# Sharing 32 one-hot groups over 20 TensorE rows instead of 21, and four operations of the last token tile taken out of the tail behind its dots

## The chip, the cores and the metric

One Trainium2 chip, one of its cores. The metric is the time of the program on the device in microseconds, the median of several runs; lower is better.

## The reference

Two transformer blocks in float32 on 256 tokens of width 2048. The change lies in the last part of the second, a retrieval of single-neuron experts (`peer_ffn`). For each token, 8 heads pick 16 experts each, so that there are 128 picks; an expert number is 128 * a + b from two keys a and b of 128 each.

```python
def chunk(args):                                  # 128 tokens, 128 picks each
    xc, ic, wc = args
    a = jnp.einsum('td,ted->te', xc, expert_u[ic])       # one dot of 2048 per pick
    a = jax.nn.gelu(a, approximate=False) * wc           # coefficient of the pick
    return jnp.einsum('te,ted->td', a, expert_v[ic])     # weighted sum of rows of v
```

`expert_u` and `expert_v` have 16384 rows of 2048.

## The kernel before

One program with a stream of instructions per engine, ordered by hand and joined by semaphores; a `wait_ge` halts its engine until a count is reached. The 256 tokens are two tiles of 128 (`tk` 0 and 1), tokens on the partitions.

**The u stage.** A "row" n (0 to 255) is pick n % 128 of tile n // 128 for all its 128 tokens: one indirect DMA by GpSimd (POOL, L563) gathers 128 rows of `peer_u`, 8 KB each, 1 MB in all, into one of 8 slots (`u_slot`, in the buffers `aring` and `ring`). VectorE then takes the dot of each partition with its token (`dot(n)`, L2513). Every fifth row from 144 to 244 (`TURN_LATE`, 21 rows) is instead dotted by TensorE (`turn_and_dot(n)`): 16 transpositions into `M` (L1184), copied by ScalarE in two halves into `turned_row` (`keep_row`, L1629), 16 matmuls into `O` (L1194). The result is the diagonal, which VectorE reads some rows later (`read_diagonal`, L2523, behind the dot of row `READ_BEHIND[n]`, 8 rows later). A slot goes to the next row once its dot is done, or, for a TensorE row, once TensorE has transposed it: POOL waits for `row_turned`. The slots are dealt out in advance; row n + 11 gets that of TensorE row n for the rows 219 to 244, row 255 that of row 244. POOL issues the gathers strictly in the order of n. Between the dots VectorE does the top-k of the second tile (`pick_part`), the last part behind row 220; `gate_exp(1)` on ScalarE (an Exp, behind row `EXP_AT` = 222) and `share_picks` turn it into weights.

**The matrices.** The second half of the columns of v (1024 of 2048) isn't gathered; it is a dense product of a 128 x 16384 matrix of coefficients `mix[tk]` with v. `mix` is made in 32 groups g of four tokens each. For a group, the one-hot vectors of the picks' keys a ("far", times the coefficient) and b ("near") are built in `hot[tk]`, and TensorE multiplies them (`spread_coefs`, L1172) into `G[n % 2]`, which ScalarE copies to `mix` (`keep_mix`, L1619). For tile 0, ScalarE builds the one-hots itself (`one_hots`, L1605, L1610, L1613), and the groups are shared among the TensorE rows from 144 on by `spreads_after(n)`: behind row n on both engines. With 21 rows that gives one and two groups in turn, groups 28 and 29 behind row 239, and 30 and 31 behind row 244.

**The tail and the burst.** For tile 1, the keys of the picks are transposed into `G[0]` (`turn_picks(1)`, L1156) and copied to `kept` (`keep_picks`, L1587) once all of tile 0 is spread; the dots go through `dots_gelu(1)` (ScalarE, L1592), `coefficients(1)` (VectorE, L2529), `turn_coefs(1)` (TensorE, L1162) and `keep_coefs(1)` (ScalarE, L1596). Then comes the burst of 32 groups: VectorE marks the one-hots of a group (`one_hots(g)`, L2551, a different function from ScalarE's) and adds a v row, ScalarE weighs "far" (`weigh_hot`, L1669), TensorE spreads, ScalarE keeps.

**The v stage.** POOL gathers for each row its 128 half rows of `peer_v` (512 KB, L575) into 5, later 9 slots; VectorE adds them with their coefficient (`v_add`, L2538 and L2541). The first two gathers may go as soon as the last u gather is out; from the third on, POOL first waits until all TensorE rows are dotted. SP loads the other half of v in 64 blocks of 1 MB (L496), from when all dots are done; TensorE multiplies them by `mix` (L1231), 4 x 128 matmuls of 512 columns. Eight of the first v rows are added by TensorE (L1222).

Of the kernel before, what the change touches and what calls it, by code (L numbers as in the profile page):

```python
# [21 lines left out]
ACT = mybir.ActivationFunctionType  # L22
AX = mybir.AxisListType.X

P = 128
# [12 lines left out]
SEL = 16  # L38
NSLOT = HEADS * SEL
EARLY = 24  # L40
TURN_EARLY = range(26, 144, 4)
TURN_LATE = range(144, 246, 5)
FREE_BEHIND = 4
READ_BEHIND = {n: n + (6 if n in TURN_EARLY else 8) for n in [*TURN_EARLY, *TURN_LATE]}
EXP_AT = 222
VSLOTS = 5
LATE_SLOTS = 4
LATE_FROM = 104
# [159 lines left out]
def on_pe(n):  # L208

    return n in TURN_EARLY or n in TURN_LATE  # L210
# [5 lines left out]
def pe_rows_before(n):  # L216

    return sum(on_pe(m) for m in range(n))
# [24 lines left out]
for _n in range(2 * NSLOT):  # L243
    _last = {_s: max([_m for _m in range(_n) if V_SLOT[_m] == _s], default=-1)
             for _s in range(VSLOTS + (LATE_SLOTS if _n >= LATE_FROM else 0))}
    _slot = min(_last, key=lambda a: _last[a])
# [5 lines left out]
def build(nc, xT, ctxT, consts, conds, conds_by_row, vecs, weights, first, ada, keysT, wsT, bs, peer_u, v_rows, v_blocks, out):  # L252
    x_kept = nc.dram_tensor("x_kept", (P, 2 * D), F32).ap()
    with ExitStack() as ctx:
        def sb(name, shape, dt=F32):
            return ctx.enter_context(nc.sbuf_tensor(name, shape, dt))

        def sem(name):
            return ctx.enter_context(nc.semaphore(name))
# [17 lines left out]
        small = sb("small", [P, 192])  # L277
# [52 lines left out]
        eps = small[:, 8:9]  # L330
# [49 lines left out]

        def spreads_after(n):

            late = pe_rows_before(2 * NSLOT) - pe_rows_before(NSLOT + SEL)
            i = pe_rows_before(n) - pe_rows_before(NSLOT + SEL)
            return range(P // 4 * i // late, P // 4 * (i + 1) // late)

        def u_slot(n):
# [45 lines left out]
        u_in = [sem(f"u_in{s}") for s in range(9)]  # L433
        v_in = [sem(f"v_in{s}") for s in range(VSLOTS + LATE_SLOTS)]
        block_in = [sem(f"block_in{s}") for s in range(BSLOTS)]
# [5 lines left out]
        turned, turned_kept = sem("turned"), sem("turned_kept")  # L441
        hot_far, hot_near, hot_weighed = sem("hot_far"), sem("hot_near"), sem("hot_weighed")
        hot_marked = sem("hot_marked")
        spread, mix_in, block_used = sem("spread"), sem("mix_in"), sem("block_used")
# [134 lines left out]
        def _(pe):  # L579
# [570 lines left out]
            def turn_picks(tk):  # L1150

                pe.wait_ge(picked, HEADS * (tk + 1))
                if tk == 1:
                    pe.wait_ge(mix_in, P // 4)
                for s in range(2):
                    mm = nc.tensor.transpose(G[0][:, s * P:(s + 1) * P], chosen_at(s, tk), ident)  # L1156
                mm.then_inc(turned, 1)

            def turn_coefs(tk):

                pe.wait_ge(coef_ready, tk + 1)
                nc.tensor.transpose(G[1][:, 0:P], dots[:, 1, tk, :], ident).then_inc(turned, 1)  # L1162

            def spread_coefs(tk, g):

                pe.wait_ge(hot_weighed, tk * (P // 4) + g + 1)
                n = tk * (P // 4) + g
                if n >= 2:
                    pe.wait_ge(mix_in, n - 1)
                far, near = hot[tk][:, g % 2, 0, :], hot[tk][:, g % 2, 1, :]  # L1170
                for k in range(4):
                    mm = nc.tensor.matmul(G[n % 2][:, k * P:(k + 1) * P], lhsT=far[:, k * P:(k + 1) * P],  # L1172
                                          rhs=near[:, k * P:(k + 1) * P], start=True, stop=True)
                mm.then_inc(spread, 1)

            def turn_and_dot(n):

                k, tk = pe_rows_before(n), n // NSLOT
                pe.wait_ge(u_in[ROW_SLOT[n]], 16 * ROW_COUNT[n])
                for half in range(2):  # L1180
                    if k > 0:
                        pe.wait_ge(row_kept, 2 * k - 1 + half)
                    for j in range(8 * half, 8 * half + 8):
                        mm = nc.tensor.transpose(M[:, j * P:(j + 1) * P], u_slot(n)[:, j * P:(j + 1) * P], ident)  # L1184
                    mm.then_inc(row_turned, 1)
                if k >= 2:
                    pe.wait_ge(diag_read, k - 1)
                if n >= NSLOT + SEL:
                    pe.wait_ge(h_kept, 1)
                for j in range(DT):  # L1190
                    if j % 8 == 0:
                        pe.wait_ge(row_kept, 2 * k + 1 + j // 8)
                    tokens = h_late[:, j, :] if n >= NSLOT + SEL else h[:, j, tk * P:(tk + 1) * P]
                    mm = nc.tensor.matmul(O[k % 2][:, 0:P], lhsT=turned_row[:, j * P:(j + 1) * P], rhs=tokens,  # L1194
                                          start=(j == 0), stop=(j == DT - 1))
                mm.then_inc(row_dotted, 1)
# [10 lines left out]
            rows_on_pe(7 * SEL, NSLOT + SEL)  # L1207
            turn_coefs(0)
            for n in range(NSLOT + SEL, 2 * NSLOT):
                if on_pe(n):  # L1210
                    turn_and_dot(n)
                    for g in spreads_after(n):
                        spread_coefs(0, g)
            turn_picks(1)
            turn_coefs(1)
            def add_row(i, half):

# [51 lines left out]
        def _(act):  # L1269
# [315 lines left out]
            def keep_picks(tk):  # L1585
                act.wait_ge(turned, 2 * tk + 1)
                nc.scalar.activation(kept[:, tk * 256:(tk + 1) * 256], G[0][:, 0:256], ACT.Copy).then_inc(turned_kept, 1)  # L1587
# [29 lines left out]
            def keep_mix(tk, g):  # L1617
                act.wait_ge(spread, tk * (P // 4) + g + 1)
                nc.scalar.activation(mix[tk][:, :, 4 * g:4 * g + 4, :],  # L1619
                                     G[g % 2][:, :].rearrange("p (t a j) -> p a t j", t=4, a=P // FREED), ACT.Copy).then_inc(mix_in, 1)  # L1620

            def keep_row(n):

                k = pe_rows_before(n)
                for half in range(2):
                    act.wait_ge(row_turned, 2 * k + half + 1)
                    if half == 0 and k > 0:
                        act.wait_ge(row_dotted, k)
                    nc.scalar.activation(turned_row[:, half * 1024:(half + 1) * 1024], M[:, half * 1024:(half + 1) * 1024],  # L1629
                                         ACT.Copy).then_inc(row_kept, 1)  # L1630
# [18 lines left out]
            for n in range(NSLOT + SEL, 2 * NSLOT):  # L1649
                if on_pe(n):  # L1650
                    keep_row(n)
                    for g in spreads_after(n):
                        one_hots(g)
                        if g > 0:
                            keep_mix(0, g - 1)
                if n == EXP_AT:
                    gate_exp(1)
            keep_mix(0, P // 4 - 1)
            keep_picks(1)
            dots_gelu(1)  # L1660
            keep_coefs(1)

# [27 lines left out]
        def _(dve):  # L1690
# [521 lines left out]
            for n in range(DT):  # L2212
                g = n // 2
# [20 lines left out]
            for b in range(4):  # L2234
                dve.wait_ge(sgu_done, b + 1)
                mixed = sq[:, D + (b % 2) * 1024:D + (b % 2 + 1) * 1024]
                for j in range(4):
                    n, at = 4 * b + j, (b % 2) * 1024 + j * TOK
# [287 lines left out]
            def coefficients(tk):  # L2526

                dve.wait_ge(gelu_done, tk + 1)
                step(tt(dots[:, 1, tk, :], dots[:, 0, tk, :], gate_w[:, tk * P:(tk + 1) * P], ALU.mult), on=coef_ready)  # L2529
# [14 lines left out]
            def one_hots(g):  # L2544

                if g >= 2:
                    dve.wait_ge(spread, P // 4 + g - 1)
                both = hot[1][:, g % 2, :, :].rearrange("p s (k n) -> p s k n", k=4)
                where = kept[:, 256:512].rearrange("p (s n) -> p s n", s=2)[:, :, 4 * g:4 * g + 4]
                keys_of_all = C("iota_keys").unsqueeze(1).unsqueeze(1).to_broadcast([P, 2, 4, P])  # L2550
                V_.tensor_tensor(both, keys_of_all, where.unsqueeze(3).to_broadcast([P, 2, 4, P]),  # L2551
                                 ALU.is_equal).then_inc(hot_marked, 1)
# [5 lines left out]
            for n in range(2 * NSLOT):  # L2558
                if not on_pe(n):
                    dot(n)  # L2560
                for m in PE_ROWS:
                    if READ_BEHIND[m] == n:
                        read_diagonal(m)
                if parts < 8 * HEADS and (n % 2 == 1 if n < SEL else n % 4 == 0):
                    pick_part(parts)
                    parts += 1
                    if parts % (4 * HEADS) == 0:
                        shares[n + 12] = parts // (4 * HEADS) - 1
                if n in shares:
                    share_picks(shares[n])  # L2570
                if n == NSLOT + SEL - 1:
                    coefficients(0)
            coefficients(1)
            dve.wait_ge(turned_kept, 4)
            dve.wait_ge(mix_in, P // 4)
            in_burst = [n for n in range(P // 4 + len(V_ON_PE)) if n not in V_ON_PE]
            for g in range(P // 4):
                one_hots(g)
                v_add(in_burst[g])

            def finish_gathered(tk):
# [151 lines left out]
```

## Time and profile before

| | |
|---|---|
| median of 3 runs | 2933.18 us (2931.37 to 2935.08) |
| the profiled execution, its time | 2935.79 us |
| its span | 2934.0 us |
| granted TensorE clock, mean | 0.946 of full speed |
| TensorE matmul / weight load busy | 2651.9 / 2064.9 us |
| VectorE busy | 2158.4 us |
| ScalarE busy | 606.2 us |
| GpSimd busy | 887.7 us |
| DMA, mean rate over the span | 319 GB/s |

The span runs from the first to the last instruction of one execution; times of single instructions are counted from its start. Tile 1's part of the u stage ends near 2394 us, the burst near 2480, and the v stage reaches to the end. Busy times are sums over stages with different limits, so what a stage is bound by has to be read from that stage.

### The profile page before, as it was taken

The page shows a single profiled execution, that of the slowest core. Times are in us where ns is not written, and L with a number is a line of the kernel's source. Part 1 is how long each engine was busy: PE and PEld are TensorE (multiplying, and loading weights), DVE is VectorE, ACT ScalarE, POOL GpSimd, SP SyncE. Part 2 cuts the span into 40 slices and gives each one's busy share as a digit, 9 for nine tenths or more (in the row PEclk, how much of TensorE's full clock was granted, in tenths as well). Part 3 has the DMA queues.
Part 4 walks back from the last instruction along what each step waited for, and adds up shares of the span by engine and source line. Part 5 has one row for each costly group of instructions (what it writes and reads, how often), then busy time and mean ns, then how long its engine had stood idle before and what let it go on. Part 6 is the DMA issues. An engine that isn't in the chain of part 4 may idle for free.

```text
span 2934.0 us, 31045 instructions
## 1 busy us (share of the span) xinstructions
PE 2651.9 (90%) x11784; PEld 2064.9 (70%) x11784; DVE 2158.4 (74%) x2986; ACT 606.2 (21%) x1279; POOL 887.7 (30%) x712
## 2 busy tenths in 40 slices
PE   6999999999999999999999998776766758999997
PEld 5888778755587688578657687666666755666665
DVE  6787476687896747425677859999999878556667
ACT  1121240200100210112000121212377776000000
POOL 1100001000010100000000025777677656556664
PEclk8999999999999999999999999888877779999999
DMA  9954469779787743334878679999999988999998
GB/s 403 421 194 157 172 240 409 326 286 358 268 338 299 284 144 141 132 115 193 356 272 326 244 304 412 421 421 420 418 420 420 401 338 292 403 414 414 413 413 348
DMA packets 147736, 935.12 MB, mean 319 GB/s; under 512 B 16400, under 2 KB 16656, under 8 KB 53136
## 3 DMA queue, kind: packets, MB, share of 16 engines
q0 software_dynamic: 101376, 604.02, 51.5%
q1 hardware_dynamic: 44784, 320.66, 28.1%
q10 hardware_dynamic: 1440, 8.59, 0.7%
q8 instruction: 89, 1.46, 0.2%
q14 instruction: 47, 0.39, 0.0%
HBM read 929.02 MB, written 4.19 MB: 318 GB/s over the span
## 4 chain that ended last, share of the span: by engine, by line
PE 56%; DMA 20%; DVE 8%; ACT 6%; POOL 6%; issue 4%; DVEq 0%; SPq 0%; ACTq 0%
PE G L591 31%; PE M L916 7%; DMA mix<-v_rows,proj 5%; DMA aring<-ada 4%; DMA acc<-v_rows,proj 4%; PE B L916 3%; DMA vec<-peer_u,proj 3%; ACT vec L1605 2%; PE M L1184 2%; DMA proj<-v_rows,proj 2%; DVE vec L2541 2%; PE G L916 2%; POOL acc L575 2%; PE G L1172 2%; POOL aring L563 1%
## 5 line engine op out<-in xcount | busy, mean ns | idle before, releaser
L591 PE MATMUL G<-h,ring 128*128 128x256 f32 x3264 | 716.2, 380 | 0.5 <-ACT h L1320 0.2
L591 PEld LDWEIGHTS G<-h,ring 128*128 128x128 f32 x3264 | 617.1, 190 | 92.1 <-issue 7.8
L548 POOL DMA_DIRECT2D aring<-ada x176 | 93.1, 529 | 1473.9 <-DVE mods L1736 1425.3
L1736 DVE CUSTOM_DVE_ANT_0 aring<-aring,acc,vec 128x2048 f32<-128x2048 f32 x160 | 372.3, 2350 | 59.7 <-DMA aring<-ada 56.7
L591 PE MATMUL G<-proj,ring 128*128 128x256 f32 x1472 | 323.1, 381 | 2.1 <-DVE proj L2082 1.2
L591 PEld LDWEIGHTS G<-proj,ring 128*128 128x128 f32 x1472 | 280.6, 191 | 42.5 <-issue 3.2
L1231 PE MATMUL M<-sq,mix 128*128 128x512 f32 x688 | 301.4, 594 | 0.0
L563 POOL DMA_INDIRECT aring<-peer_u,proj x130 | 231.7, 1783 | 207.2 <-DVE dots L2513 87.6
L1231 PEld LDWEIGHTS M<-sq,mix 128*128 128x128 f32 x688 | 203.7, 297 | 89.2 <-ACT mix L1619 0.7
L2541 DVE SCALAR_TENSOR_TENSOR vec<-acc,dots,vec 128x1024 f32<-128x1024 f32 x149 | 191.5, 1285 | 96.2 <-DMA acc<-v_rows,proj 87.5
L2513 DVE CUSTOM_DVE_ANT_0 aring<-sq,aring 128x2048 f32<-128x2048 f32 x104 | 236.5, 2291 | 30.4 <-DMA aring<-peer_u,proj 19.8
L575 POOL DMA_INDIRECT acc<-v_rows,proj x151 | 195.2, 1293 | 120.3 <-DVE vec L2541 84.5
L563 POOL DMA_INDIRECT ring<-peer_u,proj x109 | 190.4, 1747 | 67.0 <-issue 33.6
L2513 DVE CUSTOM_DVE_ANT_0 ring<-sq,ring 128x2048 f32<-128x2048 f32 x84 | 191.1, 2290 | 6.0 <-DMA ring<-peer_u,proj 5.1
L1273 ACT ACTIVATE proj<-G 128x256 f32<-128x256 f32 (+1 forms) x122 | 47.0, 385 | 611.7 <-PE G L591 597.2
L1629 ACT ACTIVATE acc<-M 128x1024 f32<-128x1024 f32 x102 | 103.0, 1023 | 286.2 <-PE M L1184 278.6
L1231 PE MATMUL M<-proj,mix 128*128 128x512 f32 x336 | 148.0, 593 | 0.0
L1194 PE MATMUL B<-h,acc 128*128 128x128 f32 x960 | 127.2, 297 | 11.3 <-ACT acc L1629 11.3
L1194 PEld LDWEIGHTS B<-h,acc 128*128 128x128 f32 x960 | 125.2, 214 | 14.1 <-issue 14.0
L1172 PE MATMUL G<-vec 128*128 128x128 f32 x256 | 51.0, 360 | 89.1 <-ACT vec L1613 85.2
L1231 PEld LDWEIGHTS M<-proj,mix 128*128 128x128 f32 x336 | 99.7, 297 | 44.9 <-DMA proj<-v_blocks 0.7
L1184 PE MATMUL M<-cst,ring 128*128 128x128 f32 x400 | 75.5, 368 | 57.9 <-DMA ring<-peer_u,proj 57.9
(497 smaller groups left out, 3647.3 us busy)
## 6 DMA issues: line engine op xcount, KB each, us to landing
ring<-weights SPq DMA_DIRECT2D x219, 1024.0 KB, 5.0
aring<-ada POOLq DMA_DIRECT2D x176, 1024.0 KB, 8.8
sq<-v_blocks SPq DMA_DIRECT2D x43, 1024.0 KB
proj<-v_blocks SPq DMA_DIRECT2D x21, 1024.0 KB
ring<-first SPq DMA_DIRECT2D x16, 896.0 KB, 11.5
sq<-ada POOLq DMA_DIRECT2D x8, 1024.0 KB, 21.0
acc<-ada POOLq DMA_DIRECT2D x4, 1024.0 KB, 18.8
proj<-ada POOLq DMA_DIRECT2D x4, 1024.0 KB, 23.4
```

Of the source, the lines that this page charges most:

```text
L563: pool.indirect_dma_start(u_slot(n), None, peer_u, where).then_inc(u_in[ROW_SLOT[n]], 16)
L575: pool.indirect_dma_start(v_slots[V_SLOT[n]], None, v_rows, where).then_inc(v_in[V_SLOT[n]], 16)
L591: mm = nc.tensor.matmul(bank[:, 0:TOK], lhsT=ring[:, slot, weights_at + t * P:weights_at + (t + 1) * P], rhs=rhs[:, t, :], start=(t == ord ...
L916: mm = nc.tensor.matmul(banks[n], lhsT=tokens, rhs=columns, start=(k == 0), stop=(k == 7))
L1172: mm = nc.tensor.matmul(G[n % 2][:, k * P:(k + 1) * P], lhsT=far[:, k * P:(k + 1) * P], rhs=near[:, k * P:(k + 1) * P], start=True, stop=True)
L1184: mm = nc.tensor.transpose(M[:, j * P:(j + 1) * P], u_slot(n)[:, j * P:(j + 1) * P], ident)
L1194: mm = nc.tensor.matmul(O[k % 2][:, 0:P], lhsT=turned_row[:, j * P:(j + 1) * P], rhs=tokens, start=(j == 0), stop=(j == DT - 1))
L1231: mm = nc.tensor.matmul(M[:, tk * HALF + half * 512:tk * HALF + (half + 1) * 512], lhsT=mix[tk][:, j // FREED, :, j % FREED], rhs=blocks[j ...
L1629: nc.scalar.activation(turned_row[:, half * 1024:(half + 1) * 1024], M[:, half * 1024:(half + 1) * 1024], ACT.Copy).then_inc(row_kept, 1)
L1736: V_.tensor_tensor_reduce(out=tile, in0=tile, in1=vector, scale=1.0, scalar=bias, op0=ALU.mult, op1=ALU.add, accum_out=column).then_inc(ad ...
L2513: V_.tensor_tensor_reduce(out=u_slot(n), in0=sq[:, tk * D:(tk + 1) * D], in1=u_slot(n), scale=1.0, scalar=0.0, op0=ALU.mult, op1=ALU.add, ...
L2541: V_.scalar_tensor_tensor(out=y, in0=v_slots[V_SLOT[n]], scalar=c, in1=y, op0=ALU.mult, op1=ALU.add).then_inc(v_added, 1)
```

## The change

- `spreads_after` shares the 32 groups of tile 0 over the first 20 of the late TensorE rows: 30 and 31 now stand behind row 239, none behind row 244. The new order of the groups from row 219 on: 24 behind 219, 25 and 26 behind 224, 27 behind 229, 28 and 29 behind 234, 30 and 31 behind 239.
- The picks of tile 1 are transposed ahead of row 234 and copied at once; a group that writes the same bank (28) waits for the copy.
- The diagonal of row 244 is read behind row 255 instead of 252.
- Behind the Exp of tile 1, ScalarE does a Gelu on one column that nobody reads, which makes the Gelu's table load stand there.
- VectorE marks the one-hots of groups 0 and 1 of tile 1 behind rows 248 and 252, and no longer waits for the coefficients' copy before the burst.

```diff
@@ -42,7 +42,10 @@
 TURN_LATE = range(144, 246, 5)
 FREE_BEHIND = 4
 READ_BEHIND = {n: n + (6 if n in TURN_EARLY else 8) for n in [*TURN_EARLY, *TURN_LATE]}
+READ_BEHIND[TURN_LATE[-1]] = 2 * NSLOT - 1
 EXP_AT = 222
+PICKS_TURNED_AT = TURN_LATE[-3]
+MARKED_AT = {248: 0, 252: 1}
 VSLOTS = 5
 LATE_SLOTS = 4
 LATE_FROM = 104
@@ -380,8 +383,10 @@
 
         def spreads_after(n):
 
-            late = pe_rows_before(2 * NSLOT) - pe_rows_before(NSLOT + SEL)
+            late = len(TURN_LATE) - 1
             i = pe_rows_before(n) - pe_rows_before(NSLOT + SEL)
+            if i == late:
+                return range(0)
             return range(P // 4 * i // late, P // 4 * (i + 1) // late)
 
         def u_slot(n):
@@ -1151,7 +1156,7 @@
 
                 pe.wait_ge(picked, HEADS * (tk + 1))
                 if tk == 1:
-                    pe.wait_ge(mix_in, P // 4)
+                    pe.wait_ge(mix_in, spreads_after(PICKS_TURNED_AT)[0] - 1)
                 for s in range(2):
                     mm = nc.tensor.transpose(G[0][:, s * P:(s + 1) * P], chosen_at(s, tk), ident)
                 mm.then_inc(turned, 1)
@@ -1159,6 +1164,8 @@
             def turn_coefs(tk):
 
                 pe.wait_ge(coef_ready, tk + 1)
+                if tk == 1:
+                    pe.wait_ge(mix_in, P // 4)
                 nc.tensor.transpose(G[1][:, 0:P], dots[:, 1, tk, :], ident).then_inc(turned, 1)
 
             def spread_coefs(tk, g):
@@ -1167,6 +1174,8 @@
                 n = tk * (P // 4) + g
                 if n >= 2:
                     pe.wait_ge(mix_in, n - 1)
+                if n == spreads_after(PICKS_TURNED_AT)[0]:
+                    pe.wait_ge(turned_kept, 3)
                 far, near = hot[tk][:, g % 2, 0, :], hot[tk][:, g % 2, 1, :]
                 for k in range(4):
                     mm = nc.tensor.matmul(G[n % 2][:, k * P:(k + 1) * P], lhsT=far[:, k * P:(k + 1) * P],
@@ -1207,11 +1216,12 @@
             rows_on_pe(7 * SEL, NSLOT + SEL)
             turn_coefs(0)
             for n in range(NSLOT + SEL, 2 * NSLOT):
+                if n == PICKS_TURNED_AT:
+                    turn_picks(1)
                 if on_pe(n):
                     turn_and_dot(n)
                     for g in spreads_after(n):
                         spread_coefs(0, g)
-            turn_picks(1)
             turn_coefs(1)
             def add_row(i, half):
 
@@ -1653,10 +1663,13 @@
                         one_hots(g)
                         if g > 0:
                             keep_mix(0, g - 1)
+                    if n == TURN_LATE[-2]:
+                        keep_mix(0, P // 4 - 1)
                 if n == EXP_AT:
                     gate_exp(1)
-            keep_mix(0, P // 4 - 1)
-            keep_picks(1)
+                    nc.scalar.activation(small[:, 10:11], eps, ACT.Gelu)
+                if n == PICKS_TURNED_AT - 1:
+                    keep_picks(1)
             dots_gelu(1)
             keep_coefs(1)
 
@@ -2570,12 +2583,15 @@
                     share_picks(shares[n])
                 if n == NSLOT + SEL - 1:
                     coefficients(0)
+                if n in MARKED_AT:
+                    dve.wait_ge(turned_kept, 3)
+                    one_hots(MARKED_AT[n])
             coefficients(1)
-            dve.wait_ge(turned_kept, 4)
             dve.wait_ge(mix_in, P // 4)
             in_burst = [n for n in range(P // 4 + len(V_ON_PE)) if n not in V_ON_PE]
             for g in range(P // 4):
-                one_hots(g)
+                if g >= len(MARKED_AT):
+                    one_hots(g)
                 v_add(in_burst[g])
 
             def finish_gathered(tk):
```

## Rows read from the trace of the kernel before

**Rows 1.** Windows: busy time of each engine, granted clock, DMA share, GB/s.

```profile
core 0: us, PE busy (x) PEld busy (x) DVE busy (x) ACT busy (x) POOL busy (x), PEclk, DMA share, GB/s
2240.00:2300.00 60.00, 39.16 (x250) 37.52 (x250) 57.68 (x103) 45.09 (x107) 43.24 (x25) 0.73 1.01 413
...
2394.00:2404.00 10.00, 3.21 (x11) 2.26 (x11) 2.96 (x6) 5.14 (x13) 1.31 (x2) 0.50 0.86 312
...
2600.00:2700.00 100.00, 100.00 (x234) 69.23 (x234) 60.70 (x49) 0.00 (x0) 62.77 (x50) 1.00 1.02 413
...
2360.00:2370.00 10.00, 7.84 (x69) 7.44 (x68) 7.17 (x8) 8.29 (x21) 7.19 (x6) 1.00 0.99 378
```

**Rows 2.** The chain that ended last: start, duration, engine, tile, line.

```profile
2121.63 3.31 PE M L1184 x16
...
2176.17 3.21 PE M L1184 x16
...
2192.69 3.43 PE M L1184 x16
...
2203.35 3.27 PE M L1184 x16
...
2380.15 3.43 PE M L1184 x16
```

**Rows 3.** Timeline of ScalarE, 2325 to 2405.

```profile
2328.43 0.31 ACT L1583 ACTIVATE proj<-proj 128x128 f32<-128x128 f32 x1
2330.51 1.02 ACT L1629 ACTIVATE acc<-M 128x1024 f32<-128x1024 f32 x1 [1.77 <-PE M L1184]
...
2343.37 2.43 ACT L1605 ACTIVATE vec<-cst 128x128 f32<-128x128 f32 x8
...
2348.68 2.43 ACT L1605 ACTIVATE vec<-cst 128x128 f32<-128x128 f32 x8
...
2398.76 1.28 ACT L1592 ACT_TABLE_LOAD   x1
2400.05 0.31 ACT L1592 ACTIVATE dots<-dots 128x128 f32<-128x128 f32 x1
...
2402.94 1.28 ACT L1669 ACTIVATE proj<-proj,cst 128x128 f32<-128x128 f32 x4 [1.41 <-DVE proj L2551]
```

**Rows 4.** Timeline of POOL, 2358 to 2386: the last u gathers.

```profile
2358.19 1.36 POOL L563 DMA_INDIRECT aring<-peer_u,proj  x1 [6.09 <-PE M L1184]
...
2383.83 1.73 POOL L563 DMA_INDIRECT aring<-peer_u,proj  x1 [5.73 <-PE M L1184]
```

**Rows 5.** Timeline of VectorE, 2364 to 2403.

```profile
2364.87 2.29 DVE L2513 CUSTOM_DVE_ANT_0 aring<-sq,aring 128x2048 f32<-128x2048 f32 x1 [0.21 <-DMA aring<-peer_u,proj]
...
2387.35 0.29 DVE L2523 CUSTOM_DVE_ANT_0 att<-B,cst 128x128 f32<-128x128 f32 x1 [2.59 <-PE B L1194]
2387.57 0.08 DVE L2523 DVE_READ_ACCUMULATOR2_ANT dots<- 128x1 f32 x1
...
2391.99 2.29 DVE L2513 CUSTOM_DVE_ANT_0 aring<-sq,aring 128x2048 f32<-128x2048 f32 x1
...
2401.62 1.23 DVE L2551 TENSOR_TENSOR proj<-cst 128x1024 f32<-128x1024 f32 x1 [0.93 <-ACT cst L1596]
2402.76 0.75 DVE L2538 TENSOR_SCALAR vec<-acc,dots 128x1024 f32<-128x1024 f32 x1
```

**Rows 6.** Timeline of TensorE, 2364 to 2408.

```profile
2364.88 1.91 PE L1184 MATMUL M<-cst,ring 128*128 128x128 f32 x16
...
2383.35 3.96 PE L1194 MATMUL B<-sq,acc 128*128 128x128 f32 x32
...
2397.66 0.66 PE L1156 MATMUL G<-cst,seeds 128*128 128x128 f32 x2 [0.78 <-ACT mix L1619]
...
2404.32 3.65 PE L1172 MATMUL G<-proj 128*128 128x128 f32 x16 [3.10 <-issue]
```

**Rows 7.** Timeline of SP's DMA queue, 2380 to 2480.

```profile
2394.31 0.80 SPq L496 DMA_DIRECT2D sq<-v_blocks  x2
```

## The prediction

> **What bounds the kernel now.** I read the windows first, to see which engine is full in which stretch; then the chain that ended last, for the order that sets the pace around the edited lines; then the timelines of the five engines over the last 60 us ahead of the v stage, where all edits but one act.
>
> The reader is to see three things. In the u stage the DMA engines are full (share 1.01, 413 GB/s) and VectorE works 57.68 of 60 us; in the v stage TensorE works 100.00 of 100 us and the DMA engines are full again (1.02) [rows 1]. Between them lies a pause: in the 10 us from 2394 VectorE works 2.96 us [rows 1]. The edit aims at that pause, which is the serial tail last dot, Gelu, product, transposition, one-hots, first spread.
>
> The chain holds the second thing. From 2121.63 on, TensorE's transpositions of a u row (L1184) follow one another through ScalarE's one-hots with no DMA among them, up to row 244's at 2380.15 [rows 2]. A row and its groups run in series: TensorE transposes, ScalarE keeps the two halves and builds the one-hots of each group (L1605, L1610, L1613), TensorE spreads them, and only then comes the next row, since the code puts `spread_coefs` ahead of the next `turn_and_dot`. One group from row to row costs 10.66 us, two cost 16.52 [rows 2]: a group is worth 5.86 us of this chain. Of ScalarE's own time it is 5.31 us, from 2343.37 to 2348.68 [rows 3].
>
> The third: row 255, the last, goes to the slot of row 244, so its gather waits until TensorE has transposed row 244. POOL issues it at 2383.83, after idling 5.73 us for just that (M L1184) [rows 4]; the dot that reads it starts at 2391.99 and is the last [rows 5]. The end of the u stage hangs on when row 244 is transposed.
>
> **The change, part by part.**
>
> *Groups ahead of row 244.* Sharing 32 groups over 20 rows puts 32 of them ahead of row 244 instead of 30 (and 30 instead of 28 ahead of row 239, one or two more ahead of each row from 189 on). No group disappears; two move in front of the transposition on which the last gather waits. At 5.86 each that is 11.7 us; the lower bound is ScalarE's 2 x 5.31 = 10.6 us [rows 3].
>
> *Picks turned at row 234.* The two transpositions are 0.66 us on TensorE [rows 6], and now stand in the same chain: +0.7. ScalarE's copy of them falls into its wait for the row's first half. Behind the dots they were not last anyway: what goes there is counted in the tail below.
>
> *Gelu table at the Exp.* The load ahead of the Gelu took 1.28 us [rows 3]. Now it runs behind the Exp, which ended at 2328.74, and ScalarE's next work began at 2330.51 [rows 3]: a gap of 1.77 us takes 1.28 and a tiny activation (0.2 to 0.3). But after the new order the row ahead has one group and TensorE is back sooner; I take +0.4, bounds 0 and 0.7. The functions between (Abs, Relu, Copy) ran behind the Exp without a load of their own.
> The Trainium skill (ScalarE: Activation LUTs, What ACT_TABLE_LOAD costs) puts a switch at 1.28 us and a drain of 1.38. Here the Gelu starts 1.29 us after the load [rows 3], so no drain shows; by the page the sum would be 1.4 us lower.
>
> So row 244 is late by D = 11.7 + 0.7 + 0.4 = 12.8 us. Upwards: row 239's transposition took 1.91 us at a granted clock of 1.00 (2.4 GHz), against 3.4 in the earlier rows, where the mean was 0.73 [rows 1, 2, 6]. If rows 234 and 239 lose that, TensorE having waited longer before them, 3.0 us more; with 0.7 for the table D is at most 16.1. Downwards 10.6 + 0.7 = 11.3.
>
> *Last gather and dot.* Issue at 2383.83 + 12.8 = 2396.6. From issue to dot it was 8.16 us (2383.83 to 2391.99), and for row 245, also sent after a POOL stall (6.09 us), 6.68 us (2358.19 to 2364.87) [rows 4, 5]. The queue will be emptier than it was, but two v gathers still follow at once; I take 7.3. The dot starts at 2403.9 and ends at 2406.2.
> The Trainium skill (DMA: Bandwidth & Descriptors, Anatomy of one DMA) fits 2.0 us + bytes / 436 GB/s, an estimate of 4.4 us for this 1 MB. Both rows are longer; by the page the sum would be 2.9 us lower.
>
> *Diagonal of row 244 behind row 255.* It stood behind row 252 and VectorE idled 2.59 us for it [rows 5]. That stall goes, yet what is late next is the data of row 255. The read now follows the last dot: 0.29 + 0.08 us [rows 5], so the Gelu can start at 2406.6. TensorE finished row 244 7.2 us after it began (2380.15 to 2387.31) [rows 2, 6], now at 2400.2: not the last.
>
> *Two one-hots among the dots.* 2 x 1.23 us on VectorE [rows 5]. Its own path: it must read row 239's diagonal behind row 247, ready at 2364.88 + 12.8 + 7.2 = 2384.9; then eight dots (18.3), both one-hots (2.5) and two reads (0.7) end at 2406.4, beside 2406.6 by the data. So they cost nothing while the gather is late, and up to 2.5 us where it isn't. In the tail they save the wait of `weigh_hot(0)`, from 2401.62 to 2402.94: 1.3 us [rows 3, 5].
>
> *Tail.* The Gelu started at 2400.05, the first spread at 2404.32 [rows 3, 6]. New: Gelu at 2406.6 (+6.5), spread 1.3 us closer behind it, at 2409.5: **+5.2 us**. VectorE's first v row was at 2402.76; it now comes some 0.7 us after the Gelu, at 2407.3 (+4.5), but the third one-hot waits for the first spread, as before. POOL's v gathers from the third on wait for row 244's dot, now 2400.2 + 0.8; they land before 2410 at the pace seen, in time. The burst and the v stage are each one full engine, so I carry the shift over whole.
>
> In one line: change = D + x - 8.16 - 6.7, where x is issue to dot and 6.7 is what the tail saves (5.4 from the end of the last dot and its diagonal to the Gelu, 1.3 to the spread). 12.8 + 7.3 - 8.16 - 6.7 = 5.2. The profiled execution: span 2934.0 to 2939.2, its time 2935.79 to 2941.0. The median lies 2.6 us below that execution, so 2933.18 + 5.2 = 2938.4. Ends of this case: 11.3 + 6.68 - 14.86 = +3.1, and 16.1 + 8.16 - 14.86 = +9.4: 2936.3 to 2942.6.
>
> **Rivals.**
> *The chain has room, and the tail alone decides* (the other side). If the groups fit into waits, D is 0 and the change is -6.7: 2926.5. For it: ScalarE idles 1.77 us and more in each row [rows 3], and the DMA engines are full in the u stage whatever TensorE does. Against it: those idle pieces are its waits for TensorE inside the series, and the chain shows no piece on which a matrix could be built. It decides below D = 7.6, some 1.2 groups.
> *Late gather and blocks collide.* SP sends two 1 MB blocks when the dots are done, at 2394.31 [rows 7], into the pause. Now they go at 2406, together with the burst's v gathers. 2 MB at 413 GB/s are 5.1 us; if VectorE's v adds wait for all of it: +10.3, 2943.5. Against it: the DMA engines are not full in the burst, and blocks are needed only at its ninth group.
> *The shift isn't carried.* The burst or the v stage catches up by having more rows at hand: about 2933. Against it: the v stage's full TensorE and DMA [rows 1].
>
> **How the numbers follow.** Forecast 0.62, room in the chain 0.12, collision 0.16, not carried 0.10. 0.2% is 5.9 us, about what a measurement here can tell from no change; it lies above 2939.1, or below 2927.3. The forecast's own range puts 0.25 of its 0.62 above 2939.1; with the collision 0.41 slower. Faster: 0.11, out of the first rival. Same: 0.48. The range 2930 to 2943.5 leaves out the first rival and the upper part of the collision, 0.2 in all.
>
> **What would show it.** Right: TensorE transposes row 244 near 2393, with groups 30 and 31 behind row 239; POOL waits over 10 us ahead of its last u gather; the DMA share in 2385 to 2403 falls below 0.9; no table load ahead of the last Gelu, which starts near 2406.6 and is followed by the first spread within 3.1 us. Wrong: row 244 transposed before 2388; the last dot earlier than 2400; a first spread later than the shift but an unchanged end.

## The result and the profile after

The changed kernel takes 2940.47 us (median of 12 runs, 2930.99 to 2945.83), the kernel before, run beside it, 2933.57 us (12 runs, 2926.94 to 2937.41): a ratio of 1.0022, 95% interval 1.0014 to 1.0031. It is 6.9 us slower; the forecast was 5.2 us. The profiled execution has a span of 2940.2 us against 2934.0.

Executions of one kernel scatter by ten microseconds and more, so I compare medians for the whole and use a trace for its inner distances alone. The table counts each trace from its first u gather (1715.2 us before, 1713.9 after); the columns are read off the timelines of POOL, TensorE and VectorE.

| us | row 144 transposed | 144 to 244 | last u gather | last dot | last Gelu | first spread | burst, first to last spread | to the end of VectorE |
|---|---|---|---|---|---|---|---|---|
| before | 396.0 | 268.8 | 668.6 | 676.8 | 684.8 | 689.1 | 75.9 | 453.7 |
| changed | 396.2 | 279.3 | 679.4 | 686.0 | 688.6 | 691.5 | 80.8 | 454.0 |
| difference | +0.2 | +10.5 | +10.8 | +9.2 | +3.8 | +2.4 | +4.9 | +0.3 |

In this pair of traces 2.4 us are lost by the first spread and 4.9 in the burst, and the v stage carries the shift on. Both are single executions; how far other traces bear this out is said below. The timeline of POOL holds the last three u gathers that waited for TensorE, and the first v gathers behind them:

```profile
2359.91 2.18 POOL L568 DMA_INDIRECT aring<-peer_u,proj  x1 [0.76 <-PE M L1193]
...
2376.64 0.94 POOL L568 DMA_INDIRECT ring<-peer_u,proj  x1 [7.09 <-PE M L1193]
...
2393.37 1.92 POOL L568 DMA_INDIRECT aring<-peer_u,proj  x1 [9.21 <-PE M L1193]
2395.59 1.89 POOL L580 DMA_INDIRECT acc<-v_rows,proj  x1 [0.30 <-issue]
2397.79 1.92 POOL L580 DMA_INDIRECT acc<-v_rows,proj  x1 [0.30 <-issue]
2400.01 3.00 POOL L580 DMA_INDIRECT acc<-v_rows,proj  x1 [0.30 <-issue]
```

Row 255's gather went out at 2393.37 after 9.21 us of waiting, where it was 2383.83 after 5.73 [rows 4]. VectorE's timeline around it:

```profile
2380.85 0.29 DVE L2536 CUSTOM_DVE_ANT_0 att<-B,cst 128x128 f32<-128x128 f32 x1 [4.67 <-PE B L1203]
...
2383.28 1.22 DVE L2564 TENSOR_TENSOR proj<-cst 128x1024 f32<-128x1024 f32 x1
...
2399.92 2.29 DVE L2526 CUSTOM_DVE_ANT_0 aring<-sq,aring 128x2048 f32<-128x2048 f32 x1 [1.01 <-DMA aring<-peer_u,proj]
2402.13 0.08 DVE L2526 DVE_READ_ACCUMULATOR2_ANT dots<- 128x1 f32 x1
2402.13 0.29 DVE L2536 CUSTOM_DVE_ANT_0 att<-B,cst 128x128 f32<-128x128 f32 x1
...
2403.19 0.75 DVE L2551 TENSOR_SCALAR vec<-acc,dots 128x1024 f32<-128x1024 f32 x1
...
2407.50 1.23 DVE L2564 TENSOR_TENSOR proj<-cst 128x1024 f32<-128x1024 f32 x1 [2.15 <-PE G L1181]
2410.61 1.28 DVE L2554 SCALAR_TENSOR_TENSOR vec<-acc,dots,vec 128x1024 f32<-128x1024 f32 x1 [1.88 <-DMA acc<-v_rows,proj]
```

The old stall for row 244's diagonal (2.59 us [rows 5]) is gone, and VectorE idles 4.67 us for row 239's instead, then 1.01 us for row 255's data. Behind the first spread the third v row isn't there in time: 1.88 us. ScalarE and TensorE, each with its own timeline:

```profile
2328.05 1.28 ACT L1593 ACT_TABLE_LOAD   x1
2329.34 0.31 ACT L1593 ACTIVATE proj<-proj 128x128 f32<-128x128 f32 x1
2329.67 1.28 ACT L1670 ACT_TABLE_LOAD   x1
2330.97 0.20 ACT L1670 ACTIVATE small<-small 128x1 f32<-128x1 f32 x1
2331.08 2.16 ACT L1639 ACTIVATE acc<-M 128x1024 f32<-128x1024 f32 x2
...
2402.52 0.31 ACT L1602 ACTIVATE dots<-dots 128x128 f32<-128x128 f32 x1 [8.36 <-DVE dots L2536]
2403.73 0.28 ACT L1606 ACTIVATE cst<-G 128x128 f32<-128x128 f32 x1 [0.89 <-PE G L1169]
2404.03 1.28 ACT L1682 ACTIVATE proj<-proj,cst 128x128 f32<-128x128 f32 x4
```

```profile
2355.88 0.64 PE L1161 MATMUL G<-cst,seeds 128*128 128x128 f32 x2
...
2387.61 2.07 PE L1181 MATMUL G<-vec 128*128 128x128 f32 x8 [3.93 <-ACT vec L1623]
2389.48 3.62 PE L1193 MATMUL M<-cst,aring 128*128 128x128 f32 x16
2392.89 3.95 PE L1203 MATMUL B<-sq,acc 128*128 128x128 f32 x32
...
2405.41 3.76 PE L1181 MATMUL G<-proj 128*128 128x128 f32 x16 [1.72 <-issue]
...
2413.60 2.04 PE L1232 MATMUL B<-proj 128*128 128x512 f32 x2 [1.44 <-DMA proj<-v_rows,proj]
```

Group 31 is spread at 2387.61, directly ahead of row 244. The Gelu has no load ahead of it and starts 0.1 us behind the diagonal; the first spread follows 2.89 us later instead of 4.27 [rows 3, 6]. The windows (columns as in [rows 1]) show the end of the u stage, the time up to the first spread, and the v stage:

```profile
2385.00:2403.00 18.00, 9.23 (x56) 9.04 (x56) 16.55 (x18) 5.93 (x11) 8.71 (x4) 0.69 0.74 280
2403.00:2406.00 3.00, 1.06 (x4) 0.80 (x5) 2.19 (x3) 2.24 (x8) 2.39 (x3) 0.50 0.89 303
...
2600.00:2700.00 100.00, 100.00 (x234) 69.22 (x234) 60.35 (x49) 0.00 (x0) 61.08 (x50) 1.00 1.02 415
```

While POOL waited for row 244 the DMA engines were no longer full: a share of 0.74 in the 18 us up to 2403, where the forecast had said below 0.9. The v stage is as full as before [rows 1].

### The profile page after: what moved, and what is told of

Same layout as the page of the kernel before. It is cut to its first block, busy times and chain, and to the rows that moved or that the text cites. A ratio compares the mean times of both kernels' runs of the same rounds, so it can differ in the third digit from the quotient of the medians.

```text
span 2940.2 us, 31047 instructions
## 1 busy us (share of the span) xinstructions
PE 2653.8 (90%) x11784; PEld 2065.7 (70%) x11784; DVE 2158.6 (73%) x2986; ACT 605.6 (21%) x1280; POOL 889.6 (30%) x712
## 4 chain that ended last, share of the span: by engine, by line
PE 53%; DMA 22%; DVE 10%; ACT 6%; POOL 5%; issue 3%; DVEq 0%; SPq 0%; ACTq 0%
PE G L596 28%; DMA acc<-v_rows,proj 7%; PE M L921 7%; DMA aring<-ada 4%; DMA mix<-v_rows,proj 3%; PE B L921 3%; DMA vec<-peer_u,proj 3%; ACT vec L1615 2%; DMA aring<-peer_u,proj 2%; PE M L1193 2%; DVE vec L2554 2%; POOL acc L580 2%; DMA proj<-v_rows,proj 2%; PE G L921 2%; POOL aring L568 2%
## 5 line engine op out<-in xcount | busy, mean ns | idle before, releaser
L568 POOL DMA_INDIRECT ring<-peer_u,proj x109 | 188.7, 1731 | 79.7 <-issue 33.6
L1203 PE MATMUL B<-h,acc 128*128 128x128 f32 x960 | 127.3, 297 | 12.3 <-ACT acc L1639 11.7
## 6 DMA issues: line engine op xcount, KB each, us to landing
ring<-first SPq DMA_DIRECT2D x16, 896.0 KB, 10.9
```

The source lines that it names most:

```text
L568: pool.indirect_dma_start(u_slot(n), None, peer_u, where).then_inc(u_in[ROW_SLOT[n]], 16)
```

## The experiments

Theory A: two groups ahead of row 244 hold up what waits for TensorE's rows. The rivals are named in the expectations. "Before" ran beside all of them. Ratios are to the kernel before.

**Groups alone.** The kernel before with this:

```diff
-            late = pe_rows_before(2 * NSLOT) - pe_rows_before(NSLOT + SEL)
+            late = len(TURN_LATE) - 1
             i = pe_rows_before(n) - pe_rows_before(NSLOT + SEL)
+            if i == late:
+                return range(0)
```

> The kernel before with the sharing of the groups over 20 rows alone. Theory A (two groups ahead of row 244 hold up the last gather): row 244 is transposed some 10 us later than before, the last dot too, and the tail keeps its 10.0 us from last dot's end to first spread or loses little of it (the groups are all kept before the dots end, so the picks can be turned ahead of the dots' end: about 1.7 us less); the total is 6 to 12 us slower than before, so as slow as the whole change or slower. Theory B (the slower time comes from another part, such as the one-hots on VectorE or the earlier turning): within 3 us of before.

2940.69 us, 1.0027 (1.0015 to 1.0039): as slow as the whole change. Row 244 came 276.1 us behind row 144, and the last dot 7.8 us later than before (684.6 against 676.8). On VectorE's timeline the last three dots follow without a gap, although the last gather's data lay there, so here it was VectorE's late start behind row 239's diagonal that set the end:

```profile
2396.19 0.29 DVE L2525 CUSTOM_DVE_ANT_0 att<-B,cst 128x128 f32<-128x128 f32 x1 [4.45 <-PE B L1196]
...
2396.41 2.34 DVE L2515 CUSTOM_DVE_ANT_0 ring<-sq,ring 128x2048 f32<-128x2048 f32 x1
...
2398.68 2.28 DVE L2515 CUSTOM_DVE_ANT_0 aring<-sq,aring 128x2048 f32<-128x2048 f32 x1
...
2400.89 2.28 DVE L2515 CUSTOM_DVE_ANT_0 aring<-sq,aring 128x2048 f32<-128x2048 f32 x1
```

The expectation missed one thing. From the start of the last dot to the first spread it took 6.6 us instead of 12.3, although the tail's own instructions were untouched. ScalarE's timeline shows why:

```profile
2396.87 1.28 ACT L1594 ACT_TABLE_LOAD   x1
2403.22 0.31 ACT L1594 ACTIVATE dots<-dots 128x128 f32<-128x128 f32 x1 [5.07 <-DVE dots L2515]
```

With the groups done earlier, the table load is over long before the last dot. So before the change it was group 31, with its copy, the picks' copy and the load behind it, that held the Gelu up. By these traces moving the groups alone brings 5.7 of the 6.8 us that the tail gains in the changed kernel.

By the medians the groups cost time, so theory A stands and B falls. How the cost reaches the end is less clear. In this one trace the first spread is 2.1 us later than before (691.2) and the burst 1.8 us longer (77.7), less than the 6.5 us between the medians.

**All but the groups.** The changed kernel with 21 rows again:

```diff
-PICKS_TURNED_AT = TURN_LATE[-3]
+PICKS_TURNED_AT = TURN_LATE[-2]
...
-            late = len(TURN_LATE) - 1
+            late = len(TURN_LATE)
             i = pe_rows_before(n) - pe_rows_before(NSLOT + SEL)
-            if i == late:
-                return range(0)
...
-                    if n == TURN_LATE[-2]:
+                    if n == TURN_LATE[-1]:
                         keep_mix(0, P // 4 - 1)
```

> The changed kernel with the groups shared over 21 rows as before; the picks are then turned ahead of row 239 instead of 234, the rest of the change stays. Theory A: row 244 is transposed within 1.5 us of before, the last dot starts near 2392 to 2394, the first spread waits for group 31's copy (near 2398) and comes near 2400; 3 to 6 us faster than before. Theory B: as slow as the changed kernel, 5 to 7 us slower than before.

2931.09 us, 0.9988 (0.9980 to 0.9997): some 3 us faster than before. Row 244 was transposed 2.6 us later than before, where at most 1.5 was expected. The last dot is back at 676.9 us after the first gather (676.8 before), the first spread at 687.8 (689.1). ScalarE's timeline shows what bounds it now: the Gelu starts right behind the copy of group 31, 5.5 us after the last diagonal was read.

```profile
2399.53 0.60 ACT L1627 ACTIVATE mix<-G 128x512 f32<-128x512 f32 x1 [1.68 <-PE G L1179]
2400.02 0.30 ACT L1600 ACTIVATE dots<-dots 128x128 f32<-128x128 f32 x1
```

So the two orders trade one wait for the other: groups behind row 244 delay the Gelu, groups ahead of it delay the last dots.

**Looser waits for TensorE's rows.** The changed kernel with this:

```diff
-READ_BEHIND = {n: n + (6 if n in TURN_EARLY else 8) for n in [*TURN_EARLY, *TURN_LATE]}
+READ_BEHIND = {n: n + (6 if n in TURN_EARLY else 11) for n in [*TURN_EARLY, *TURN_LATE]}
...
-    _slot = min(_free, key=lambda a: _last[a] + (FREE_BEHIND if on_pe(_last[a]) else 0))
+    _slot = min(_free, key=lambda a: _last[a] + ((8 if _n == 2 * NSLOT - 1 else FREE_BEHIND) if on_pe(_last[a]) else 0))
```

> The changed kernel, but row 255 goes to the slot of row 248 instead of 244, and each late TensorE row's diagonal is read 11 rows later instead of 8. Theory A: the groups still push row 244 back to near 2389, yet the last gather no longer waits for it and VectorE no longer for row 239; the last dot starts some 3 us earlier than in the changed kernel and the total falls by 2 to 4 us. Theory B (the last dots are late because of the DMA rate or VectorE's own work): last dot and total within 1 us of the changed kernel.

2938.14 us, 1.0012 (1.0004 to 1.0021), where the changed kernel has 1.0022 (1.0014 to 1.0031): 0.10% or 2.9 us less, but the two intervals overlap, so the gain isn't shown. The last gather goes out at 670.7 and the last dot starts at 679.7, 6.3 us earlier than in the changed kernel (686.0), with no gap on VectorE ahead of it. Row 244 still came 275.7 us behind row 144. So in this trace neither the last gather nor row 239's diagonal holds the dots up any more, as A has it; of the 6.4 us gained by the first spread (685.1) the medians show less than half.

**The burst: blocks held back.** The burst took 80.8 us instead of 75.9. Theory C blames SP's two early blocks. The first of three kernels holds both:

```diff
+                if j == 0:
+                    sp.wait_ge(spread, P // 4 + 3)
```

the second holds only the second block:

```diff
+                if j == 1:
+                    sp.wait_ge(spread, P // 4 + 12)
```

and the third has no block before the end of the burst and does the eight early matmuls later:

```diff
-EARLY_DENSE = {8: 0, 12: 1, 16: 2, 20: 3, 24: 4, 28: 5, 25: 6, 29: 7}
+EARLY_DENSE = {}
...
-                if j == 2:
+                if j == 0:
                     sp.wait_ge(spread, P // 2)
```

> The changed kernel, but SP holds its first two 1 MB blocks until the third spread of the burst is done. Theory C (these blocks collide with the first v gathers, which is why the burst takes 80.8 us instead of 75.9): VectorE's wait for its third v row shrinks from 1.9 us to below 0.5, the burst takes 76 to 78 us, the total falls by 3 to 5 us. Theory D (the burst is longer because the v gathers from the third on start late, after row 244's dot): the burst stays at 80 us or over, the total within 1.5 us.

> The changed kernel, but the second of the two early 1 MB blocks is held until the twelfth spread of the burst is done (it is needed only at the burst's group 24). Theory C (the pause was not idle for the DMA: two blocks and v rows 2 to 4 went through it, and what no longer fits is paid in the burst): v rows 2 to 4 land some 2.5 us earlier, the burst takes 77 to 79 us instead of 80.8, the total is 2 to 3 us below the changed kernel. Theory D (blocks don't matter, only the late start of the v gathers): burst over 80, total unchanged.

> The changed kernel without any block before the end of the burst, and without the eight early matrix products that read them (they follow in the v stage). Theory C: with the blocks gone the burst falls to 76 to 77 us, VectorE has next to no wait for v rows. Theory D: it stays at 79 us or more. The total says nothing for either, since the v stage gets 4.8 us of products and the first block's transfer to wait for: 5 to 10 us slower.

In this order 2939.11 us, 1.0024 (1.0012 to 1.0037); 2939.52 us, 1.0022 (1.0010 to 1.0033); 2947.99 us, 1.0060 (1.0039 to 1.0080). Bursts of 79.3, 79.7 and 80.4 us. With no block at all in it, the burst is as long as before the edit, although VectorE waited 1.7 us for v rows in all. The waits of that last kernel's burst (who waited for whom: total, times, longest):

```profile
POOL proj L580 <- PE B L1232: 9.3, 6, 2.9
...
DVE proj L2564 <- PE G L1181: 4.7, 4, 2.2
...
DVE vec L2554 <- DMA acc<-v_rows,proj: 1.7, 4, 0.8
```

With both blocks held, VectorE's wait for v rows in the burst fell from 3.9 to 2.1 us and the burst by 1.5 us. So the blocks explain part of that wait and not the longer burst, and theory C falls as the main cause. The bursts of 79.3 and 79.7 us fell between what C and D expected, and the third, 80.4, did as D expected, so D, the late start of the v gathers, is neither confirmed nor ruled out. The third kernel also takes eight products away from TensorE in the burst, so it doesn't change the blocks alone.

**Looser waits and one block held.** Both edits shown above together.

> The changed kernel with row 255 in the slot of row 248, late diagonals read 11 rows later, and the second early block held until the twelfth spread. Theories A and C together: from the first u gather to the first spread 685 to 687 us (689.1 before, 691.5 in the changed kernel), a burst of 77 to 79 us, the total 1 to 4 us faster than before. If A holds and C does not, the burst takes 80 to 81 us and the total is that of before or slower.

2937.91 us, 1.0011 (0.9997 to 1.0025). Its profiled execution was one of two near 2922.6 us while the other ten lay between 2931 and 2943, so its short inner distances (first spread at 678.9, burst 77.0) speak for that execution alone. By the medians the held block adds nothing to the looser waits (1.0012), and the hoped for gain over before isn't there.

**One-hots back in the burst.** `MARKED_AT = {}` in the changed kernel.

> The changed kernel with both one-hot groups of tile 1 back in the burst. VectorE's last dots lose 2.3 us of other work, but the last dot hangs on its gather and moves by 1 us at most; weighing waits for the one-hots again, so from the last Gelu to the first spread it is 4.3 us instead of 2.9. Theory C: the longer pause gives the v rows 1.4 us more to land and the burst is shorter by about as much, so the total stays within 1.5 us of the changed kernel. Theory E (the tail's savings reach the end in full): 1 to 2 us slower than the changed kernel.

2939.69 us, 1.0025 (1.0009 to 1.0040), against 1.0022: no difference to be told. From last Gelu to first spread it took 3.4 us in this trace, against 2.9; the last dot moved from 686.0 to 684.8; the burst took 82.7. A gain or cost of marking ahead is too small to be told; E is not confirmed.

**TensorE's v rows.** All eight v rows that TensorE adds use slot 4, one after the other, and POOL, which issues in order, waits for each (`v_summed`). Theory F: the burst has no room in that loop. The edit, on four kernels (the changed one, all but the groups, the one before, and all but the groups with the looser waits):

```diff
-                if g % 4 >= 2:
-                    add_row(g // 4, g % 4 - 2)
+                if g % 4 == 3:
+                    add_row(g // 4, 0)
+                    add_row(g // 4, 1)
```

> The changed kernel, but TensorE adds both halves of its v row behind the burst's group 4i + 3 instead of one behind 4i + 2 and one behind 4i + 3. Theory F (all v rows that TensorE adds use one slot; the loop of adding, gathering and landing takes as long as four groups, so the burst has no room of its own, and the head start that row 4 had in the pause is gone after the change): the row may land 2.3 us later and the slot's loop is shorter, so TensorE's wait for v rows falls from 4.8 us to below 1, the burst takes 76 to 78 us, and the total is 3 to 5 us below the changed kernel. If F is wrong the burst stays at 80 to 81 us.

> The change without its new sharing of the groups (21 rows, picks turned ahead of row 239), with both halves of TensorE's v rows added at once. Theories A and F: first spread 1 to 3 us earlier than before, burst 76 us or below; 3 to 5 us faster than before, at least as fast as the same kernel without the second edit (ratio 0.9988).

> The kernel before with both halves of TensorE's v rows added at once, nothing else. Theory F: row 4 landed well ahead of its use there, so the loop rarely held the burst up; the burst takes 75 to 76 us (75.9 before) and the total is within 1.5 us of before.

> As the second of these, and row 255 in the slot of row 248, late diagonals read 11 rows later. Theory A: with 21 rows the first spread waits for group 31's copy, not for the last dot, so looser slots gain little: within 1.5 us of the same kernel without them, 3 to 6 us faster than before.

2939.79 us, 1.0024 (1.0011 to 1.0037); 2931.48 us, 0.9993 (0.9980 to 1.0006); 2938.20 us, 1.0013 (0.9998 to 1.0027); 2934.24 us, 0.9999 (0.9984 to 1.0014). Bursts of 81.4, 79.2, 79.6 and 79.9 us. None of the hoped for gains came, and the burst of the kernel before was to stay at 75 to 76 us. The edit doesn't shorten the loop: the slot was released behind group 4i + 3 already, and now its first half is added later as well. On the kernel before, where row 4 landed 6.5 us ahead of the first spread in this trace, the burst was 3.7 us longer, and this wait grew from 5.9 us to

```profile
POOL proj L575 <- PE B L1222: 15.6, 7, 3.0
```

A longer hold of POOL by TensorE's rows went with a longer burst there; no run shortens that hold alone. In the changed kernel the wait is 10.9 us:

```profile
POOL proj L580 <- PE B L1232: 10.9, 6, 3.3
...
PE B L1232 <- DMA proj<-v_rows,proj: 4.8, 5, 1.9
```

An edit that releases the slot earlier (both halves behind 4i + 2) wasn't tried.

## Why the prediction held, and where it did not

- *Groups ahead of row 244*: that they cost the time is shown by two kernels, groups alone (1.0027) and all but them (0.9988). The size was off. D was set at 12.8 us; from row 144 to row 244 the changed trace took 10.5 us more, the groups alone 7.3 more (276.1 against 268.8). The step took every group at 5.86 us; two rows with two groups took 15.1 us instead of 16.5, as 2217.3 to 2232.4, and each of them began with a transposition of 1.91 us instead of 3.4. The upper bound of the forecast had rows 234 and 239 lose that speed, and they did (3.33 and 3.62 us); other rows gained it.
- *Picks at row 234*: 0.64 us for 0.66, as costed. *Table at the Exp*: the load stood where it was put; ScalarE was 0.6 us late for the first half and made it up by copying both halves in one go, so it cost about 0.1, not 0.4. The Gelu followed its inputs without any gap, so the load of [rows 3], 1.28 us, is off its path; the groups moved ahead would have taken it off too, as the first experiment shows. Of the drain that the Trainium skill adds (ScalarE: Activation LUTs, What ACT_TABLE_LOAD costs) this trace shows nothing either.
- *Last gather and dot*: 6.55 us (2393.37 to 2399.92) for 7.3. By the Trainium skill (DMA: Bandwidth & Descriptors, Anatomy of one DMA) the estimate is 4.4; the trace doesn't agree.
- *What is late next*: as said, row 255's data (1.01 us) and row 239's diagonal (4.67 us, read at 2380.85; forecast 2384.9). The two are close to each other, as the sum had them (2406.4 and 2406.6): the groups alone were set by VectorE.
- *Tail*: forecast 6.7 us saved; measured 6.8, from 12.3 us between last dot's start and first spread (2391.99 to 2404.32) to 5.5 (2399.92 to 2405.41). The forecast didn't say which edit saves it: the groups bring 5.7 of it by themselves.
- *Signs*: POOL waited 9.21 us and not over 10, and the last dot began at 2399.92, just inside what was named as a sign of being wrong (earlier than 2400).
- *The burst is full, so the shift is carried over whole*: this step failed. I had v rows 2 to 4 landed before 2410 and called it in time. By their last packets they landed 4.4, 6.1 and 7.4 us behind the first spread (9.9, 7.2 and 0.9 us ahead of it before): row 2 at 2409.8, where VectorE was free for it at 2408.7. The first spread was late by 2.4 us and not 5.2, and the burst longer by 4.9: two errors of opposite sign, and the sum, 7.3, fell near the forecast by their meeting. That is luck. The rival "late gather and blocks collide" had the place of the second right; its cause, the blocks, made only part of it.

How firm is the split into 2.4 and 4.9 us? Six traces are of kernels that share the changed kernel's order of groups and its slots (the changed one, the three with blocks held, one-hots back, rows at once). Rows 144 to 244 took 275.9 to 279.8 us in them and the last dot began at 680.9 to 686.0, against 268.8 and 272.0, and 676.8 and 679.8, in the two traces with the order of before. So the later dots are borne out. The first spread came at 686.4 to 691.5 against 689.1 and 691.4: no loss by the first spread is. The bursts were 79.3 to 82.7 us against 75.9, 76.2 and 77.7 in the three traces of before, all but the groups, and groups alone.

What stays open is why the burst is longer. VectorE is busy as long in it as before (72.5 and 72.6 us); its idle time grew from 3.3 to 8.3 us, and 3.4 of that within the first 10 us. The windows, before and then changed, each from the first spread, for 10 us and for the whole burst:

```profile
2404.32:2414.32 10.00, 8.35 (x42) 6.50 (x43) 9.44 (x9) 7.58 (x22) 6.12 (x5) 0.83 0.57 165
2404.32:2480.22 75.90, 60.90 (x302) 42.36 (x302) 72.58 (x62) 56.96 (x163) 55.21 (x39) 0.93 0.80 256
...
2405.41:2415.41 10.00, 7.64 (x26) 6.08 (x27) 6.03 (x6) 5.49 (x17) 6.11 (x5) 0.50 1.02 414
2405.41:2486.21 80.80, 64.66 (x302) 45.80 (x303) 72.47 (x61) 57.20 (x163) 55.09 (x40) 0.86 0.83 279
```

VectorE's waits in the same two bursts, for TensorE's spreads and for v rows:

```profile
DVE proj L2551 <- PE G L1172: 1.1, 2, 0.6
DVE vec L2541 <- DMA acc<-v_rows,proj: 0.9, 2, 0.7
...
DVE proj L2564 <- PE G L1181: 4.0, 4, 2.2
DVE vec L2554 <- DMA acc<-v_rows,proj: 3.9, 5, 1.9
```

Both waits grew by 3 us. In the first 10 us the DMA share is 1.02 instead of 0.57, so the forecast's argument against the collision, that the DMA engines are not full in the burst, failed there; and the granted clock is 0.50 (1.2 GHz) instead of 0.83. Three things go with long bursts, and none is shown to be the cause.

- *Late v rows*: rows 2 to 4 landed 4.2 to 7.5 us behind the first spread in the kernels with 80.8, 81.4 and 82.7 us. But with row 4 landed 3.0 us behind it the kernel without the new groups took 76.2 us, and the one without blocks, with row 4 at 4.2, took 80.4.
- *POOL's wait for TensorE's slot*: it was made worse and never removed, and the kernel with the second block held had 6.3 us of it and a burst of 79.7 us, where before it was 5.9 with 75.9.
- *TensorE's clock*, which no run tested: the mean granted clock over the burst was 0.93 before (75.9 us), 0.91 and 0.90 with 76.2 and 77.7, 0.86 in the changed kernel (80.8), 0.84, 0.84 and 0.82 with 81.4, 82.7 and 80.4; in the others it was 0.87 to 0.91 with 77.0 to 81.0 us. A lower clock makes spreads later (eight matmuls of one take 2.08 us at 2410.09, where the clock is 0.50, against 1.16 before at 2408.99), and later data leaves TensorE idle; the traces don't say which came first. The executions of one kernel differ the same way: of the 30 of before that ran beside the first experiments, the shortest, 2922.97 us, had a mean of 0.950, the longest, 2940.23, of 0.944.

## What to carry to other kernels

When work is moved ahead of an operation to shorten a tail, list who waits for that operation: here a ring slot and a diagonal read, both feeding the last dots. Work moved ahead can shorten the tail and lengthen what comes before it, so count both. A pause in compute may still be used by transfers, which give the next stage a head start; that shortening it is worth less than its length fits these runs, but isn't shown. And price a serial chain by its own pitch, compare two traces only after aligning them at an event ahead of the change, and take more than one trace of each kernel before a difference of a few microseconds is read from them.

## What the runs showed of the hardware

In the last kernel of the last group, with diagonals read 11 rows later, rows 144 to 244 took 251.5 us instead of 268.8. TensorE's dots wait for VectorE there, its transpositions are short, and the granted clock averages 0.83 to 0.89 over 2120 to 2360 against 0.73 to 0.77 before. TensorE's timeline:

```profile
2258.13 1.91 PE L1191 MATMUL M<-cst,aring 128*128 128x128 f32 x16
2265.05 5.47 PE L1201 MATMUL B<-sq,acc 128*128 128x128 f32 x32 [5.00 <-DVE dots L2535]
2270.35 1.06 PE L1179 MATMUL G<-vec 128*128 128x128 f32 x8
```

A transposition of 1.91 us instead of 3.4 (2.4 GHz instead of a mixture with 1.2) with the wait moved between the transposition and the dot was not expected. The changed kernel with the same later reads took 275.7 us in one trace and 269.5 in another, so the later reads alone don't bring it about each time. It is one execution: the first spread came 10.3 us earlier than before, and the median of that kernel, with a burst 4.0 us and a v stage 4.3 us longer, was that of before.
